# The key sums of an mLSTM block: from a rounded product onto four rows to fp32 products in four 32-column pieces

## Chip, cores and metric

One Trainium2 chip, one launch on 8 cores. Each core owns 256 of the 2,048 tokens, and no core talks to another. The metric is the device time of the slowest core in microseconds (us).

## What is computed

A decoder block: token mixing (an mLSTM and a gated linear attention, 4 heads each), memory cross-attention, an MLP, and RMSNorms between them. The part that matters here is the normaliser of the mLSTM state:

```python
wk = jnp.exp(g - m_new[..., None])[..., None] * kc
C_new = decay[..., None, None] * C + jnp.einsum('bhsd,bhse->bhde', wk, vc)
n_new = decay[..., None] * n + jnp.sum(wk, axis=2)
...
den = jnp.sum(s, axis=-1) + w_inter * jnp.einsum('bhtd,bhd->bht', qc, n)
```

`n` is, for each head, a decayed running sum over tokens of the weighted keys, 128 numbers for each of 4 heads.

## The kernel before

Each core walks over groups of 256 tokens (2 tiles of 128). Groups 0 to 6 are tokens ahead of its own and only build the state that its own tokens, group 7, start from. Large products are split into a rounded part and a remainder (`_hi`, `_lo`, type fp32r, TensorE's fast form) and run as three products (`three`, lines 1703 to 1707: hi x hi, hi x lo, lo x hi). Small ones run in plain fp32.

The work of each engine is written out by hand in the order of issue: five blocks for SyncE, GpSimd, ScalarE, VectorE and TensorE. Semaphores connect them. PSUM is four bank pairs; the list USES names for each use of a pair the pair and how often it is filled, and `filled`, `may_fill` and `read_out` are the waits that come from it. A pair's next use may be filled when the last has been read. Pair 2 carries, among others, `rbc{g}` and then `cols{g-1}` at the start of each group.

In the order of TensorE a group g from 2 to 6 is: `spread` (rbc, the row scales spread over partitions, line 1714), `gate_product` (lines 1725, 1726), `turn_weights(g-1)` (cols: the key weights by token, and the decays of the heads, lines 1829, 1832), keys 0 and 1 (`key_product`, K01), the turned keys of the group before (lines 1840, 1849), the GLA keys and decays (line 1793), keys 2 and 3 (K23), and `sums(g-1)`: G0, G1, H0 to H3, the products of keys with normalised rows, and last `n{g-1}`, the key sum (line 1819). Group 7 has no GLA key product between the turned keys and K23; behind it come the projections of the core's own tokens, first `MQ`, whose third column tile is put into a pair that VectorE must have emptied of H2.

VectorE's order in a group g: `rbc_out` (line 1137), the low halves of the rows (line 1283), the gates (lines 1150 to 1175), `conv_in` (u, line 1188), the low halves of the turned keys, the convolution taps (kc, line 1196), `weigh_keys` (ktw, line 1297: the turned keys times their weights, in fp32), the decays, taps again, then `add_gla`, `add_head` (px, line 1235) and last `add_keys(g-1)` (lines 1269 to 1277). In group 7 the splits of the MQ weights (w_lo, line 1383) stand between the four `add_head`.

The key sum itself: TensorE multiplies ones (128 rows x 4 columns, fp32r) with kt_hi and kt_lo, the two halves of ktw, 512 columns wide. All four output rows hold the same sums of all heads. `add_keys` adds them into nrow, a 4 x 512 view of stC, each row scaled by its own head's decay. After the last group `turn_sums(0)` transposes, for each head, a 4 x 128 piece of nrow (line 1980), and `turn_low(0)` copies from each the column of its own head into nst (line 1432).

ScalarE's `rows_squares` sums the squares of the rows; what it writes beside the sums is junk, and for the second tile this junk goes into ktw. `split_rows(g)` on ScalarE waits until `n{g-1}` is filled.

Of the kernel before, what the change touches and what calls it, by code (L numbers as in the profile page):

```python
# [18 lines left out]
F32 = mybir.dt.float32  # L19
F32R = mybir.dt.float32r  # L20
ACT = mybir.ActivationFunctionType
ALU = mybir.AluOpType
AX = mybir.AxisListType

P = 128
D = 1024
SEQ = 2048
CORES = 8
OWN = SEQ // CORES
G_OWN = CORES - 1  # L30
HALO = 4
WIDE = HALO + OWN
TILES = OWN // P
KT = D // P
COLS = 512
HEADS = 4
HD = 128
DK = 64
XHD = 256
MEM = 256  # L40
# [116 lines left out]
def program(nc, A, out):  # L157
    ctx = ExitStack()
    with ctx:
        def sb(name, shape, dt=F32, stack=None):  # L160
            return (stack or ctx).enter_context(nc.sbuf_tensor(name, shape, dt))
# [5 lines left out]
        ident = sb("ident", [P, P])  # L167
        causal = sb("causal", [P, P])
        ones = sb("ones", [P, P])
        sel4 = sb("sel4", [HEADS, HEADS, P])  # L170
        ones_r = sb("ones_r", [P, HEADS], F32R)
        gains = sb("gains", [P, 5, KT])
        conv_w = sb("conv_w", [P, CONV, KT])
        conv_b = sb("conv_b", [P, KT])
# [8 lines left out]
        xt_lo = sb("xt_lo", [P, KT, WIDE], F32R)  # L183
        ht_hi, ht_lo = xt_hi[:, :, 0:OWN], xt_lo[:, :, 0:OWN]
        xr = sb("xr", [P, TILES, D])
        tok = sb("tok", [P, TILES, D])
        group_rows = [tok, xr]
        u = sb("u", [P, HEADS, WIDE])
        kc = sb("kc", [P, HEADS, OWN])
        sg = sb("sg", [P, HEADS, OWN])  # L190
# [2 lines left out]
        decay = sb("decay", [P, 2, OWN])  # L193
        ekw = sb("ekw", [P, 2, OWN])
        rbc = sb("rbc", [P, 2, WIDE])
        mbc = sb("mbc", [P, MEM])
        gT = sb("gT", [G_ROWS, OWN])
        gates8 = sb("gates8", [R_F + HEADS, OWN])
        rows = sb("rows", [HEADS, 8, OWN])
# [1 line left out]
        small4 = sb("small4", [HEADS, 5])  # L201
        S_M, S_NP, S_PL, S_DEC = range(4)

        def dec_of(g):
            return small4[:, S_DEC + g % 2:S_DEC + g % 2 + 1]
# [7 lines left out]
        cols = sb("cols", [P, 20])  # L213
        bend = sb("bend", [P, 2])
        edec2 = [sb(f"edec{k}", [P, 2]) for k in range(2)]
        nst = sb("nst", [P, HEADS])
        stC = sb("stC", [P, HEADS, HD + 1])
        nrow = stC[0:HEADS].rearrange("p h n -> p (h n)")[:, 0:COLS]
        stS = sb("stS", [P, 2, HD])
        hss, hvar, hln, hy0, hy1, hscale = (sb(n, [P, 2, TILES, HEADS])  # L220
                                            for n in ("hss", "hvar", "hln", "hy0", "hy1", "hscale"))
# [15 lines left out]
        kt_hi = sb("kt_hi", [P, TILES, COLS], F32R, early)  # L237
        kt_lo = sb("kt_lo", [P, TILES, COLS], F32R, early)
        ktw = sb("ktw", [P, TILES, COLS], F32, early)
# [108 lines left out]
        def free_of(use):  # L348
            return pair_free[PAIR_OF[use]]

        def bank(use):
            return pair[PAIR_OF[use]]

        def both(use):

            return pair[PAIR_OF[use]][:].rearrange("p b n -> p (b n)")
# [12 lines left out]
        def over(view, shape):  # L369
            return view.to_broadcast(shape)  # L370
# [126 lines left out]
        def _(pool):  # L497
            link = chained(pool, pool_step)
# [13 lines left out]
            link(nc.gpsimd.memset(wg_raw[:], 0.0))  # L512
            link(nc.gpsimd.memset(ones[:], 1.0))
            link(nc.gpsimd.memset(rbc[:, 0, 0:HALO], 0.0))
            link(nc.gpsimd.memset(small4[:], 0.0))
            nc.gpsimd.memset(ones_r[:].bitcast(F32), 1.0).then_inc(const_made, 1)
            for to, col, n in ((R_I, C_MI, HEADS), (R_F, C_MF, HEADS), (R_A, C_GA, RANK)):
                pool.dma_start(wg_raw[:, :, to:to + n], A["w_in"][:, col:col + n].rearrange("(k p) n -> p k n", p=P))\
                    .then_inc(wg_in, 16)
# [117 lines left out]
        def _(act):  # L637
# [11 lines left out]
            def squares(src, junk):  # L649

                for i in range(TILES):
                    run(junk[i], src[:, i, :], ACT.Square, accum_out=ss[:, i:i + 1]).then_inc(norm_ss, 1)
# [26 lines left out]
            def rows_squares(g):  # L679
                if g:  # L680
                    act.wait_ge(rows_in[g % 2], 16 * (g // 2 + g % 2))
                else:
                    for half in range(2):
                        act.wait_ge(half_rows_in[half], 16)
                if g > 1:
                    act.wait_ge(kt_lo_ready, TILES * (g - 1))
                squares(group_rows[g % 2], [sg[:].rearrange("p h n -> p (h n)"), ktw[:].rearrange("p i n -> p (i n)")])

            def row_logs(g):

# [402 lines left out]
        def _(dve):  # L1093
# [175 lines left out]
            def add_keys(g):  # L1269
                use = f"n{g}"  # L1270
                filled(dve, use)
                new = bank(use)[0:HEADS, 0, :]
                if g == 0:
                    ins = copy(nrow, new)
                else:
                    ins = stt(out=nrow, in0=nrow, scalar=dec_of(g), in1=new, op0=ALU.mult, op1=ALU.add)
                ins.then_inc(free_of(use), 1)

            def split_rows(g):
# [146 lines left out]
            def turn_low(kt):  # L1426
                use = f"MT{kt}"
                dve.wait_ge(mt_hi_ready, kt + 1)
                if kt == 0:
                    own = both(use)[:, 6 * P:6 * P + HEADS * HEADS].rearrange("p (h k) -> p h k", k=HEADS)  # L1430
                    for h in range(HEADS):
                        copy(nst[:, h:h + 1], own[:, h, h:h + 1])
                tt(mt_lo[:, kt % 3, :], both(use)[:, 0:768], mt_hi[:, kt % 3, :].bitcast(F32), ALU.subtract)\
                    .then_inc(free_of(use), 1)

# [68 lines left out]
            split("GR", 2, 3)  # L1504
            level_sums(0, 1)
            filled(dve, "mbc")
            copy(mbc[:], bank("mbc")[:, 0, 0:MEM]).then_inc(free_of("mbc"), 1)
            split("GR", 3, 6)
            dve.wait_ge(m_exp, 3)
            filled(dve, "S0")  # L1510
# [59 lines left out]
            def km_scale(b):  # L1570

                for k in range(2):
                    use = f"WK{b}"
                    filled(dve, use, k + 1)
                    if b:
                        dve.wait_ge(km_lo_ready, k + 1)
                    tt(u[:, 2 * k:2 * k + 2, 0:MEM], by_tiles(bank(use)[:, k, :]),
                       over(mbc[:].unsqueeze(1), [P, 2, MEM]), ALU.mult).then_inc(free_of(use), 1)

            def add_rows(use, half):  # L1580
                for i in range(TILES):
# [113 lines left out]
        def _(pe):  # L1695
# [110 lines left out]
            def sums(g):  # L1806

                pe.wait_ge(xn_lo_ready, TILES * (g + 1))
                read_out(pe, f"gkT{g}", 2)
                sum_rows(f"G0{g}", gt_hi, gt_lo, slice(0, P))  # L1810
                sum_rows(f"G1{g}", gt_hi, gt_lo, slice(P, 2 * P))
                pe.wait_ge(kt_lo_ready, TILES * (g + 1))
                for h in range(HEADS):
                    sum_rows(f"H{h}{g}", kt_hi, kt_lo, slice(h * HD, (h + 1) * HD))
                use = f"n{g}"
                may_fill(use)
                for i in range(TILES):
                    for k, right in enumerate((kt_hi, kt_lo)):
                        ins = mm(bank(use)[0:HEADS, 0, :], ones_r[:], right[:, i, :],
                                 start=(i == 0 and k == 0), stop=(i == TILES - 1 and k == 1))  # L1820
                ins.then_inc(full_of(use), 1)

            def turn_weights(g):
# [147 lines left out]
            def turn_sums(kt):  # L1971

                use = f"MT{kt}"
                may_fill(use)
                for k, j in enumerate((2, 3, 4, 5, 0, 1)):
                    ins = transpose(both(use)[:, k * P:(k + 1) * P], px[:, j, kt * P:(kt + 1) * P], ident[:])  # L1976
                if kt == 0:
                    for h in range(HEADS):
                        at = 6 * P + HEADS * h
                        ins = transpose(both(use)[:, at:at + HEADS], nrow[:, h * HD:(h + 1) * HD],  # L1980
                                        ident[0:HEADS, 0:HEADS])
                ins.then_inc(full_of(use), 1)


# [274 lines left out]
```

## Time and profile before

| | us |
|---|---|
| median of 3 runs | 747.85 (747.71 to 748.15) |
| the profiled execution | 747.73 |
| its span, slowest core (core 7) | 746.0 |
| spans of the 8 cores | 742.8 to 746.0 |
| TensorE busy | 729.4 (98%) |
| VectorE busy | 535.5 (72%) |
| ScalarE busy | 425.6 (57%) |
| GpSimd busy | 123.5 (17%) |

The profile is of one execution, on its slowest core. PE is TensorE's matmul, PEld its weight load, DVE is VectorE, ACT ScalarE, POOL GpSimd. An fp32 product stands in it as two records of the same line (two passes), an fp32r product as one. Durations of matmuls overlap, since they are pipelined: the pitch from one start to the next is what a matmul costs. The mean granted clock of TensorE is 0.994 on this core.

### The profile page before, as it was taken

The numbers are of one execution on the slowest core, as the hardware profiler recorded it, in microseconds if no ns is written. First come the engines' busy times: TensorE is split into PE (matmuls) and PEld (weight loads), VectorE is DVE, ScalarE is ACT, GpSimd is POOL, SyncE is SP. The second block draws the span as 40 slices with busy tenths as digits, with TensorE's granted clock in tenths as the row PEclk, the third lists the DMA queues.
The fourth block names the chain that finished last, engine by engine and source line by source line (L and its number), as shares of the span: only waits on it lengthen the run. The fifth ranks groups of instructions, "written<-read, shape, count | busy, mean of one in ns | idle before, by whom it ended". The sixth has DMA issues, their size and how long they took to land.

```text
span 746.0 us, 12378 instructions; the slowest of 8 cores (742.8 to 746.0 us)
## 1 busy us (share of the span) xinstructions
PE 729.4 (98%) x4928; PEld 661.9 (89%) x4928; DVE 535.5 (72%) x929; ACT 425.6 (57%) x757; POOL 123.5 (17%) x185
## 2 busy tenths in 40 slices
PE   7999899999999999999999999999999999999996
PEld 7998798989898988899988898998889998899985
DVE  2789587877787878986559887677666866666554
ACT  4676764544535454555566566666556755655552
POOL 6001323141415130800720001000000000000000
PEclk9999999999999999999999999999999999999999
DMA  8284415021653204163353335554565566666641
GB/s 215 78 39 78 68 49 95 21 58 57 34 82 48 68 2 170 50 176 114 87 179 95 115 125 193 172 174 123 181 172 170 182 188 194 181 191 196 194 145 56
DMA packets 47865, 89.74 MB, mean 120 GB/s; under 512 B 3360, under 2 KB 10672, under 8 KB 47680
## 3 DMA queue, kind: packets, MB, share of 16 engines
q1 hardware_dynamic: 46896, 87.21, 44.3%
q0 software_dynamic: 768, 1.74, 0.9%
q8 instruction: 39, 0.64, 0.3%
q14 instruction: 18, 0.15, 0.1%
q10 hardware_dynamic: 144, 0.00, 0.0%
HBM read 87.89 MB, written 1.05 MB: 119 GB/s over the span
## 4 chain that ended last, share of the span: by engine, by line
PE 56%; DVE 4%; ACT 0%; issue 0%; DVEq 0%
PE pair L1705 17%; PE pair L1706 17%; PE pair L1707 17%; DVE kc L1196 1%; PE pair L1961 1%; DVE px L1235 1%; PE pair L1976 1%; PE pair L2046 1%; DVE w_lo L1383 1%; PE pair L2125 0%; PE pair L2033 0%; PE pair L2106 0%; PE pair L2105 0%; ACT rows L641 0%; PE pair L2082 0%; PE pair L2120 0%
## 5 line engine op out<-in xcount | busy, mean ns | idle before, releaser
L1383 DVE SCALAR_TENSOR_TENSOR w_lo<-raw,gains,w_hi 128x512 fp32r<-128x512 f32 x176 | 130.9, 776 | 47.0 <-ACT w_hi L641 46.7
L641 ACT ACTIVATE w_hi<-raw,gains 128x512 fp32r<-128x512 f32 x176 | 121.5, 721 | 60.7 <-PE pair L1707 59.6
L1705 PE MATMUL pair<-xt_hi,w_hi 128*128 128x256 f32 (+1 forms) x384 | 108.1, 281 | 0.5 <-DVE px L1235 0.4
L1706 PE MATMUL pair<-xt_lo,w_hi 128*128 128x256 f32 (+1 forms) x384 | 108.0, 281 | 0.0
L1707 PE MATMUL pair<-xt_hi,w_lo 128*128 128x256 f32 (+1 forms) x384 | 107.7, 281 | 0.0
L1381 DVE TENSOR_TENSOR w_lo<-raw,w_hi 128x512 fp32r<-128x512 f32 x80 | 55.0, 692 | 48.7 <-ACT w_hi L641 48.7
L641 ACT ACTIVATE w_hi<-raw 128x512 fp32r<-128x512 f32 x80 | 50.4, 633 | 54.8 <-PE pair L1707 54.8
L1705 PE MATMUL pair<-xt_hi,wk_hi 128*128 128x260 f32 x256 | 76.0, 297 | 5.1 <-DVE wk_lo L1125 4.5
L1707 PE MATMUL pair<-xt_hi,wk_lo 128*128 128x260 f32 x256 | 73.9, 289 | 0.0
L1706 PE MATMUL pair<-xt_lo,wk_hi 128*128 128x260 f32 x256 | 73.8, 288 | 0.0
L1705 PEld LDWEIGHTS pair<-xt_hi,w_hi 128*128 128x128 f32 x384 | 72.3, 188 | 1.2 <-DVE px L1235 0.6
L1706 PEld LDWEIGHTS pair<-xt_lo,w_hi 128*128 128x128 f32 x384 | 72.2, 188 | 0.3
L1707 PEld LDWEIGHTS pair<-xt_hi,w_lo 128*128 128x128 f32 x384 | 72.4, 188 | 0.0
L1705 PEld LDWEIGHTS pair<-xt_hi,wk_hi 128*128 128x128 f32 x256 | 49.8, 194 | 6.2 <-DVE wk_lo L1125 4.3
L1196 DVE SCALAR_TENSOR_TENSOR kc<-u,conv_w,kc 128x256 f32<-128x256 f32 x96 | 46.6, 518 | 5.6 <-ACT kc L641 4.0
L1705 PE MATMUL pair<-w_hi,hid_hi 128*128 128x512 f32 x128 | 49.8, 389 | 0.0
L1706 PE MATMUL pair<-w_lo,hid_hi 128*128 128x512 f32 x128 | 49.8, 389 | 0.0
L1707 PE MATMUL pair<-w_hi,hid_lo 128*128 128x512 f32 x128 | 49.8, 389 | 0.0
L1706 PEld LDWEIGHTS pair<-xt_lo,wk_hi 128*128 128x128 f32 x256 | 49.5, 194 | 0.2
L1707 PEld LDWEIGHTS pair<-xt_hi,wk_lo 128*128 128x128 f32 x256 | 49.7, 194 | 0.0
L1235 DVE SCALAR_TENSOR_TENSOR px<-px,cols,pair 128x1024 f32<-128x1024 f32 x24 | 30.6, 1276 | 18.2 <-PE pair L1707 18.2
L1705 PE MATMUL pair<-xn_hi,kt_hi 128*128 128x512 f32 x112 | 43.6, 389 | 0.0
(356 smaller groups left out, 1881.5 us busy)
## 6 DMA issues: line engine op xcount, KB each, us to landing
raw<-in_w SPq DMA_DIRECT2D x64, 512.0 KB, 4.8
raw<-in_w_in SPq DMA_DIRECT2D x27, 512.0 KB, 4.6
raw<-in_xt SPq DMA_DIRECT2D x24, 260.0 KB, 8.1
xr<-in_xrows SPq DMA_DIRECT2D x4, 1024.0 KB, 7.0
raw<-in_wk_x SPq DMA_DIRECT2D x8, 512.0 KB, 4.9
raw<-in_w_out SPq DMA_DIRECT2D x8, 512.0 KB, 5.3
raw<-in_wq_x SPq DMA_DIRECT2D x8, 512.0 KB, 4.8
raw<-in_wv_x SPq DMA_DIRECT2D x8, 512.0 KB, 4.9
```

What stands on the lines that cost most here:

```text
L641: return nc.scalar.activation(to, src, func, **kw)
L1196: ins = stt(out=to[:, i, :], in0=u[:, i, 1 + j:1 + j + OWN], scalar=conv_w[:, j, kt0 + i:kt0 + i + 1], in1=to[:, i, :], op0=ALU.mult, op1= ...
L1235: stt(out=px[:, j, :], in0=px[:, j, :], scalar=scale, in1=both(use), op0=ALU.mult, op1=ALU.add)\
L1381: ins = tt(w_lo[:, n % RING, :], src, hi, ALU.subtract)
L1383: ins = stt(out=w_lo[:, n % RING, :], in0=src, scalar=gains[:, gain, kt:kt + 1], in1=hi, op0=ALU.mult, op1=ALU.subtract)
L1705: mm(dst, left_hi, right_hi, start=start, stop=False, skip_group_check=True)
L1706: mm(dst, left_hi, right_lo, start=False, stop=False, skip_group_check=True)
L1707: return mm(dst, left_lo, right_hi, start=False, stop=stop, skip_group_check=True)
L1961: ins = transpose(bank(use)[:, t // 2, (t % 2) * OWN + i * P:(t % 2) * OWN + (i + 1) * P], src[:, i, kt * P:(kt + 1) * P], ident[:])
L1976: ins = transpose(both(use)[:, k * P:(k + 1) * P], px[:, j, kt * P:(kt + 1) * P], ident[:])
L2046: ins = mm(dst, z, z, start=True, stop=True)
```

## The change

The key sum is made from ktw in fp32 instead of kt_hi and kt_lo. For each tile and head there is one product: ones (128 rows x 32 columns) with the head's 128 columns of ktw, into partitions 32h to 32h + 31 of the bank. So each head has its own 32 partitions, all with the same 128 sums. The second tile is added in the bank. nrow becomes a 128 x 128 view of stC. `add_keys` takes one instruction of 32 x 128 for each head (one copy of 128 x 128 for group 0), with the decay from cols, where it stands on all partitions. One transpose of the whole nrow replaces the four small ones, and one copy of every 32nd column the four copies. ones_r and its memset go; since ktw is now read by TensorE, the junk of the squares goes to a new tile, squared, whose last 256 columns are mbc later.

```diff
-        ones_r = sb("ones_r", [P, HEADS], F32R)
+        squared = sb("squared", [P, D])
-        mbc = sb("mbc", [P, MEM])
+        mbc = squared[:, D - MEM:]
-        nrow = stC[0:HEADS].rearrange("p h n -> p (h n)")[:, 0:COLS]
+        nrow = stC[:].rearrange("p h n -> p (h n)")[:, 0:HD]
...
-            link(nc.gpsimd.memset(small4[:], 0.0))
-            nc.gpsimd.memset(ones_r[:].bitcast(F32), 1.0).then_inc(const_made, 1)
+            nc.gpsimd.memset(small4[:], 0.0).then_inc(const_made, 1)
...
-                squares(group_rows[g % 2], [sg[:].rearrange("p h n -> p (h n)"), ktw[:].rearrange("p i n -> p (i n)")])
+                squares(group_rows[g % 2], [sg[:].rearrange("p h n -> p (h n)"), squared[:]])
...
             def add_keys(g):
                 use = f"n{g}"
                 filled(dve, use)
-                new = bank(use)[0:HEADS, 0, :]
                 if g == 0:
-                    ins = copy(nrow, new)
+                    ins = copy(nrow, bank(use)[:, 0, 0:HD])
                 else:
-                    ins = stt(out=nrow, in0=nrow, scalar=dec_of(g), in1=new, op0=ALU.mult, op1=ALU.add)
+                    for h in range(HEADS):
+                        at = slice(h * QUARTER, (h + 1) * QUARTER)
+                        ins = stt(out=nrow[at], in0=nrow[at], scalar=cols[at, 8 + h:9 + h], in1=bank(use)[at, 0, 0:HD],
+                                  op0=ALU.mult, op1=ALU.add)
...
                 if kt == 0:
-                    own = both(use)[:, 6 * P:6 * P + HEADS * HEADS].rearrange("p (h k) -> p h k", k=HEADS)
-                    for h in range(HEADS):
-                        copy(nst[:, h:h + 1], own[:, h, h:h + 1])
+                    copy(nst[:], both(use)[:, 6 * P:7 * P].rearrange("p (h n) -> p h n", h=HEADS)[:, :, 0])
...
                 for i in range(TILES):
-                    for k, right in enumerate((kt_hi, kt_lo)):
-                        ins = mm(bank(use)[0:HEADS, 0, :], ones_r[:], right[:, i, :],
-                                 start=(i == 0 and k == 0), stop=(i == TILES - 1 and k == 1))
+                    for h in range(HEADS):
+                        ins = mm(bank(use)[h * QUARTER:(h + 1) * QUARTER, 0, 0:HD], ones[:, 0:QUARTER],
+                                 ktw[:, i, h * HD:(h + 1) * HD], start=(i == 0), stop=(i == TILES - 1),
+                                 skip_group_check=True)
...
                 if kt == 0:
-                    for h in range(HEADS):
-                        at = 6 * P + HEADS * h
-                        ins = transpose(both(use)[:, at:at + HEADS], nrow[:, h * HD:(h + 1) * HD],
-                                        ident[0:HEADS, 0:HEADS])
+                    ins = transpose(both(use)[:, 6 * P:7 * P], nrow, ident[:])
```

QUARTER is 32, P is 128, TILES 2, HEADS 4, HD 128.

## Rows read from the trace of the kernel before

**Rows 1.** The page, first part: busy time of each engine, share, instructions

```profile
PE 729.4 (98%) x4928; PEld 661.9 (89%) x4928; DVE 535.5 (72%) x929; ACT 425.6 (57%) x757; POOL 123.5 (17%) x185
```

**Rows 2.** Busy time in stretches: start:end, length, busy us (and instructions) by engine, clock

```profile
77.00:117.00 40.00, 38.07 (x243) 34.35 (x242) 26.90 (x52) 26.56 (x45) 15.51 (x14) 0.96 0.35 62
...
237.00:277.00 40.00, 40.00 (x263) 36.26 (x262) 31.53 (x57) 19.97 (x37) 12.24 (x18) 1.00 0.22 48
```

**Rows 3.** Timeline of TensorE: start, length, line, tiles; in brackets the idle time before

```profile
79.87 0.35 PE L1725 MATMUL pair<-xt_hi,wg 128*128 128x256 f32 x1 [0.44 <-POOL xt_lo L536]
...
293.35 0.39 PE L1705 MATMUL pair<-xt_hi,wk_hi 128*128 128x260 f32 x1 [0.55 <-DVE u L1188]
...
317.80 0.39 PE L1705 MATMUL pair<-xt_hi,w_hi 128*128 128x260 f32 x1 [0.38 <-DVE px L1235]
```

**Rows 4.** Timeline of VectorE behind the sums of group 5

```profile
280.98 1.28 DVE L1235 SCALAR_TENSOR_TENSOR px<-px,cols,pair 128x1024 f32<-128x1024 f32 x1 [1.44 <-PE pair L1707]
...
282.17 0.73 DVE L1276 SCALAR_TENSOR_TENSOR stC<-stC,small,pair 4x512 f32<-4x512 f32 x1
...
282.90 0.41 DVE L1137 COPY rbc<-pair 128x256 f32<-128x256 f32 x1
...
286.19 0.84 DVE L1154 TENSOR_TENSOR gates<-gT 4x256 f32<-4x256 f32 x2
```

**Rows 5.** The chain of waits, last group: start, length, what

```profile
287.07 0.92 ACT rows L641 x2
...
292.69 0.60 DVE u L1188
...
316.55 1.21 DVE px L1235
```

**Rows 6.** Timeline of TensorE: first product of n5, and the one behind it

```profile
280.77 0.40 PE L1819 MATMUL pair<-kt_hi,ones_r 128*4 128x512 f32 x1
...
281.70 0.61 PE L1714 MATMUL pair<-diag,ones 128*128 128x128 f32 x4
```

**Rows 7.** Timeline of TensorE around the level products of one call

```profile
391.35 0.39 PE L1707 MATMUL pair<-w_hi,xt_lo 128*128 128x512 f32 x1
...
391.67 0.92 PE L2046 MATMUL pair<-Z 64*64 64x64 f32 x26
...
393.61 0.39 PE L1706 MATMUL pair<-w_lo,xt_hi 128*128 128x512 f32 x1
```

**Rows 8.** The chain of waits: fp32 products, a whole array and two row pieces

```profile
407.19 0.89 PE pair L2086 x8
...
426.74 0.65 PE pair L2120 x8
```

**Rows 9.** Timeline of VectorE: two 128x128 instructions behind each other

```profile
391.86 0.35 DVE L1481 SCALAR_TENSOR_TENSOR e<-pair,cols,causal 128x128 f32<-128x128 f32 x1 [2.62 <-ACT sg L641]
...
392.13 0.34 DVE L1483 TENSOR_SCALAR e<-pair,cols 128x128 f32<-128x128 f32 x1
```

**Rows 10.** Timeline of VectorE, then of TensorE, in group 6: rbc copy, turned weights

```profile
243.22 0.41 DVE L1137 COPY rbc<-pair 128x256 f32<-128x256 f32 x1
...
244.44 0.28 PE L1829 MATMUL pair<-ident,rows 4*128 4x4 f32 x2
```

**Rows 11.** The chain of waits: transposes for the first feature tile

```profile
328.85 0.66 PE pair L1976 x6
...
329.50 0.34 PE pair L1980 x4
```

**Rows 12.** A wait of TensorE; then stretches, the column behind POOL is the clock

```profile
20.05 0.58 PE L1705 MATMUL pair<-xt_hi,wk_hi 128*128 128x260 f32 x1 [1.95 <-DVE wk_lo L1125]
...
20.00:30.00 10.00, 9.95 (x70) 9.95 (x71) 5.92 (x14) 5.60 (x13) 1.85 (x2) 0.83 0.29 99
...
84.00:88.00 4.00, 4.00 (x23) 3.85 (x22) 3.04 (x4) 1.86 (x2) 0.00 (x0) 0.62 0.81 87
...
290.00:294.00 4.00, 3.45 (x27) 3.06 (x26) 3.86 (x9) 1.28 (x4) 0.00 (x0) 1.00 0.99 314
```

More of the change, by code:

```diff
@@ L29 @@
 OWN = SEQ // CORES
+QUARTER = 32
 G_OWN = CORES - 1
@@ L1506, in _ @@
             filled(dve, "mbc")
-            copy(mbc[:], bank("mbc")[:, 0, 0:MEM]).then_inc(free_of("mbc"), 1)
+            copy(mbc, bank("mbc")[:, 0, 0:MEM]).then_inc(free_of("mbc"), 1)
             split("GR", 3, 6)
@@ L1577, in km_scale @@
                     tt(u[:, 2 * k:2 * k + 2, 0:MEM], by_tiles(bank(use)[:, k, :]),
-                       over(mbc[:].unsqueeze(1), [P, 2, MEM]), ALU.mult).then_inc(free_of(use), 1)
+                       over(mbc.unsqueeze(1), [P, 2, MEM]), ALU.mult).then_inc(free_of(use), 1)
             def add_rows(use, half):
```

## The prediction, made before the changed kernel was timed

> **What bounds the kernel now.** The page's first part comes first: TensorE is busy 98% of the span [rows 1]. The table by stretches says where the rest lies: from 117 us on, every group of 40 us is full, while the stretch from 77 to 117 us holds 1.93 us of idle time [rows 2]. Then TensorE's own timeline: four waits for GpSimd's low halves between 79 and 84 us, the first of them in the rows, one of 0.55 us at 293.35 us for VectorE's u (line 1188), and one of 0.38 us at 317.80 us for VectorE's px [rows 3]. The last two have one cause. VectorE picks up the last head sum of group 5 at 280.98 us and is then never free: add_keys(5), rbc, xn_lo, the gates [rows 4]; the chain of waits goes on through ScalarE's rows and VectorE's u, kc and px to 317.8 us [rows 5]. So five uses of the key sum, n1 to n5, stand in a stretch where TensorE is the bound or nearly so, but behind n5 VectorE is the bound, for 37 us. That decides which part of the change is paid.
>
> **TensorE, one use.** Now a use is 2 tiles x 2 halves = 4 products of 512 columns, from 280.77 to 281.70 us: 0.93 us, 0.23 us each [rows 6]. Afterwards it is 2 x 4 = 8 fp32 products of 128 columns with 32-column weights. An fp32 product runs as two passes in the records, and eight passes of 128 columns take 0.89 us, 0.11 each [rows 8], of which 0.107 are two steps a column at 2.4 GHz (granted clock 1.00): 16 passes. No row shows four column pieces. The nearest is the level products: two 64-column pieces, 56 passes (192 and 32 records in the whole kernel, over four such calls). From the end of the 512-column product before (391.35 + 0.23 = 391.58) to where the next would have started undisturbed (393.61 - 0.23 = 393.38) is 1.80 us [rows 7]. A pass of 64 columns is half of one of 128, 0.053 us, so 28 pairs are 1.48 us: the two pieces run fully beside each other, and 0.32 us goes for entering and leaving the split array. If four pieces run beside each other, a use is 4 x 0.107 + 0.32 = 0.75 us, 0.18 less. If none does, it is 16 x 0.107 + 0.32 = 2.03 us, 1.10 more. I take the first: lines 2120's 8 passes of 128 columns come as four for the upper rows, then four for the lower, and take 0.65 us, entering included, where program order would let only one pair overlap, 7 x 0.107 = 0.75 us and more [rows 8]; so the engine starts passes of another piece ahead of ones that stand four before it.
>
> The Trainium skill, page "TensorE: Matmul & The Clock Gate", Part 3 (Packing small matmuls), says that matmuls start and end strictly in program order. By it the sum would be that of the first rival. The row of line 2120 doesn't agree with it: 0.65 us for eight passes is less than program order allows there.
>
> **VectorE, one use.** add_keys(g) is one instruction of 4x512, 0.66 us from its start to the next one's [rows 4]. It becomes four of 32x128. Nearest in size are the 128x128 ones of line 1481: 0.34 us each, 0.26 apart [rows 9]. But those start at the same partition, while these start at 0, 32, 64 and 96. The pair of line 1154, which writes from partition 0 and then 32, takes 0.84 us for two of the size of the rbc copy, which takes 0.41: no overlap, 0.02 between [rows 4]. So 4 x 0.36 = 1.44 us, 0.78 more than now. The other end is 4 x 0.26 = 1.04, 0.38 more. I take 0.78. The Trainium skill, page "VectorE: DVE Perf Modes", section "Two Vector instructions with no wait between them", has a rule on this: an instruction whose operands start in another group of 32 partitions than the one before is held until all earlier ones are done; by it the sum keeps 0.78, without it 0.38.
>
> **What waits for it.** Behind add_keys VectorE copies rbc, and that frees the bank pair in which TensorE puts cols. In group 6 the copy ends at 243.63 us and TensorE starts the turn of the weights at 244.44 [rows 10]; with 0.04 us for the hand-over, 0.77 us of slack. VectorE comes 0.78 later and TensorE 0.18 earlier: TensorE now waits some 0.2 us here, and n1 to n4 bring nothing. With the weight load after a wait uncovered, I put each of these four groups at +0.05: +0.2. Behind n5 the same delay stands on VectorE's chain [rows 4, 5] and is paid once in full: +0.78, and the stall at 293 us grows from 0.55 to about 1.3 us. n6 ends ahead of the wait at 317.80 us: its 0.18 only lengthens that wait. n0 stands ahead of the four waits for GpSimd, which don't move: nothing, and a longer n0 would be hidden there up to 1.9 us.
>
> **The turn of the sums** (kt = 0) has four small transposes, 0.34 us with their change of the array's mode, behind six of 0.11 [rows 11]. One whole transpose takes 0.11: -0.23 us, in a stretch without a wait. VectorE's four copies of one column there become one; no one waits for them.
>
> **At nothing:** the memset of ones_r (GpSimd at 3 us; its reader needs the constants at 21 us; uncovered 0.1 us); ScalarE's squares write to another tile of the same size and keep their waits, mbc moves into that tile; the last add_keys has 7 us before its reader; the DMA queues are not touched, and the first add_keys copy falls into the waits at 80 us.
>
> **Sum:** 4 x 0.05 + 0.78 - 0.23 = +0.75 us. The profiled execution took 747.73 us with a span of 746.0; the median of three is 747.85, which agrees. 747.85 + 0.75 = 748.6 us. A measurement of this kernel can tell about 0.2%, 1.5 us, from no change: this is no change that can be told.
>
> **Rivals.** (1) Passes start in program order. Then a head's second pass runs beside the next head's first only: 9 steps of 0.107 = 0.96 us and 0.32 make 1.28, 0.35 more than now. TensorE then comes late enough not to wait for VectorE: 4 x 0.35 + 0.78 - 0.23 = +1.95, 749.8 us, slower. For it: the page's rule; against it: line 2120. (2) The pieces don't run beside each other, so the change doesn't do what it says: 4 x 1.10, and behind n5 VectorE gets the sums 0.6 us after it is free (282.17), so 0.6 + 0.78 on its chain, less 0.23: +5.5, 753.4 us, slower. It decides from the point where a use takes longer than 1.3 us. Against it: the level products. (3) TensorE's clock. Where the four waits of 80 to 84 us add up to 1.9 us, the granted clock was 0.62 from 84 to 88 us, a fall to the lower of its two levels (1.2 instead of 2.4 GHz) for part of it; after a wait of 1.95 us at 20 us it was 0.83 in that stretch, and with 0.55 us at 293 it stayed at 1.00 [rows 12]. A stall of 1.3 us, behind 1.3 us of transposes, may do it. It would cost 0.38 x 4 = 1.5 us, of which the wait at 317.80 (0.38 + 0.18) hides 0.56: 748.6 + 0.9 = 749.5 us, slower. (4) VectorE's four are not held (+0.38), TensorE has no wait at the weights and keeps its 0.18 four times: -0.72 + 0.38 - 0.23 = -0.57, 747.3 us.
>
> **Numbers.** The forecast 0.42; rival 1 0.17; rival 2 0.10; rival 3 0.18; rival 4 0.13. The range runs from 747.0, a little under rival 4, to 750.6, over rivals 1 and 3 with some of their unknowns added up, and leaves out rival 2 and a little at either side. Slower by over 0.2% (from 749.35): nearly all of rivals 1 and 3, all of rival 2, 0.37. Faster (under 746.35) needs rival 4 and an array that is entered and left for free (0.32 x 4 more): 0.06. Within: 0.57.
>
> **What would show it.** In the profile after: the time from the first product of a use to the next line's (0.75, 1.28 or 2.03 us) and how many passes start at one time; the pitch of the four VectorE instructions (0.36 or 0.26); a new wait of TensorE of some 0.2 us ahead of the turned weights in groups 3 to 7; the waits at 293 us (1.3 against 0.55) and 317.8 us (0.55 against 0.38); one transpose of 0.11 behind the six; the granted clock behind 293 us. I am wrong if the groups of 40 us change in length by more than 0.2 us, or if VectorE's chain from 281 us on is not 0.8 us longer.

## The result, and the profile after

The changed kernel takes 750.83 us, median of 5 runs (750.48 to 751.34), where the kernel before, run beside it, took 747.85 (746.58 to 748.76): the ratio is 1.0039, interval 1.0025 to 1.0052. That is 3.0 us or 0.4% slower. The forecast was 748.6 with a range to 750.6. The profiled execution took 751.31 us with a span of 749.6 on its slowest core, core 5. In a few executions of the experiments one die ran slow throughout; ratios, intervals, counts of executions and the median of e9 leave these out, the other medians are of all executions.

**Each core, and TensorE's clock.** The first view to read is the list of spans and mean granted clocks by core.

```profile
core 5: 749.6 us, clock 0.987
core 6: 743.4 us, clock 0.995
```

Core 6 runs the same program as core 5 in 6.2 us less, at a higher mean clock. So before any edit is priced, these 3 us have to be split into what every core pays and what only some do.

**The edited parts.** TensorE's timeline of core 5 around one use of the key sum, to be held against [rows 6]: start, length, line, tiles.

```profile
280.63 0.39 PE L1707 MATMUL pair<-xn_hi,kt_lo 128*128 128x512 f32 x1
...
280.95 0.64 PE L1819 MATMUL pair<-ktw,ones 128*32 128x128 f32 x16
...
281.52 0.71 PE L1714 MATMUL pair<-diag,ones 128*128 128x128 f32 x4
...
282.19 0.29 PE L1726 MATMUL pair<-xt_lo,wg 128*128 128x256 f32 x1
```

And the same timeline cut to the 0.07 us from 280.90:

```profile
280.95 0.32 PE L1819 MATMUL pair<-ktw,ones 128*32 128x128 f32 x4
```

And in the kernel before, the second gate product behind the use:

```profile
282.26 0.28 PE L1726 MATMUL pair<-xt_lo,wg 128*128 128x256 f32 x1
```

Sixteen passes of 128 columns lie in 0.57 us, and four of them start within this 0.07 us: four column pieces work beside each other. The product before starts at 280.63 and would let the next one start at 280.86, 0.23 later; the first piece comes 0.09 after that. The line behind the use (1714) now takes 0.47 us up to the first gate product where it took 0.36. From where the use could start to the second gate product it was 1.49 us (280.77 to 282.26) and is 1.33 (280.86 to 282.19): 0.16 less, where 0.18 was forecast.

VectorE's timeline behind the sums of group 5, to be held against [rows 4]:

```profile
281.06 1.28 DVE L1235 SCALAR_TENSOR_TENSOR px<-px,cols,pair 128x1024 f32<-128x1024 f32 x1 [1.44 <-PE pair L1707]
...
282.25 1.41 DVE L1277 SCALAR_TENSOR_TENSOR stC<-stC,cols,pair 32x128 f32<-32x128 f32 x4
...
283.70 0.17 DVE L1135 COPY rbc<-rbc 128x4 f32<-128x4 f32 x1
...
283.88 0.42 DVE L1137 COPY rbc<-pair 128x256 f32<-128x256 f32 x1
```

The small copy of line 1135 in the kernel before, to whose start the 0.66 us of the prediction run:

```profile
282.83 0.15 DVE L1135 COPY rbc<-rbc 128x4 f32<-128x4 f32 x1
```

From the start of px to the start of the rbc copy (line 1137) it was 1.92 us (280.98 to 282.90) and is 2.82 (281.06 to 283.88): 0.90 longer, not 0.78. The four instructions take 1.41 us, and two copies behind them are held too: the small copy at 283.70 begins 0.04 us after their end, where a 128 x 128 instruction in one of the experiments below lets it begin 0.08 before its own end, and the large copy comes 0.18 after the small one instead of 0.07.

TensorE's waits, the view that groups them: engine and line, what was waited for, us in total, times, longest.

```profile
PE pair L1705 <- DVE u L1188: 1.3, 1, 1.3
PE pair L1830 <- DVE rbc L1137: 1.1, 5, 0.2
PE pair L1705 <- DVE px L1235: 0.6, 1, 0.6
```

The second row is new: five waits, one behind each of n1 to n5, in front of the turned weights. The first was 0.55 us [rows 3], the last 0.38. The timeline shows one of the five and the two others:

```profile
283.87 0.28 PE L1726 MATMUL pair<-xt_lo,wg 128*128 128x256 f32 x1
284.36 0.28 PE L1830 MATMUL pair<-ident,rows 4*128 4x4 f32 x2 [0.21 <-DVE rbc L1137]
...
294.33 0.39 PE L1705 MATMUL pair<-xt_hi,wk_hi 128*128 128x260 f32 x1 [1.30 <-DVE u L1188]
...
318.79 0.39 PE L1705 MATMUL pair<-xt_hi,w_hi 128*128 128x260 f32 x1 [0.57 <-DVE px L1235]
```

The first two of these lines in the kernel before, which has no wait there:

```profile
283.92 0.28 PE L1726 MATMUL pair<-xt_lo,wg 128*128 128x256 f32 x1
284.12 0.28 PE L1829 MATMUL pair<-ident,rows 4*128 4x4 f32 x2
```

The turn of the sums, to be held against [rows 11], first after the change and then before it:

```profile
329.69 0.82 PE L1977 MATMUL pair<-ident,px 128*128 128x128 f32 x6
330.34 0.27 PE L1979 MATMUL pair<-ident,stC 128*128 128x128 f32 x1
330.37 0.37 PE L1705 MATMUL pair<-xt_hi,w_hi 128*128 128x256 f32 x1
```

```profile
328.69 0.82 PE L1976 MATMUL pair<-ident,px 128*128 128x128 f32 x6
329.44 0.41 PE L1980 MATMUL pair<-ident,stC 4*128 4x4 f32 x4
329.77 0.39 PE L1705 MATMUL pair<-xt_hi,w_hi 128*128 128x256 f32 x1
```

From the first transpose to the product behind the last it takes 0.68 us, and before it was 1.08: 0.40 less, not 0.23. The first small transpose began 0.75 us behind the first of the six, the whole one begins 0.65 behind it. The product behind came 0.33 us after the small ones began, and comes 0.03 after the whole one, where 0.11 was forecast.

**Checkpoints.** To see what every core pays, five starts were read from TensorE's timeline of each core: the turned weights of group 3 and of group 7, the first transpose of the turn of the sums, the four-row products of lines 2031/2033 (they spread rows of numbers over the partitions ahead of the level products), and the end. In us:

| | before | after |
|---|---|---|
| group, mean of groups 3 to 6 | 39.67 | 39.83 |
| turned weights of group 7 to the turn of the sums | 44.57 | 45.34 |
| turn of the sums to the columns of the own tokens | 55.94 | 55.53 |
| those columns to the four-row products | 3.54 | 3.54 |
| four-row products to the end, fastest core | 357.8 | 357.8 |
| turned weights of group 3 to the end, fastest core | 620.6 | 621.5 |

Within the first four lines all cores of a kernel agree to 0.05 us. The groups give 4 x 0.15 (39.83 less 39.675), the stretch from the turned weights of group 7 to the turn 0.77, the turn -0.41. The start of group 3 is 0.13 later on cores that nothing else disturbs. Together every core pays **+1.09 us**.

**The rest is TensorE's clock.** The fifth line of the table is for the fastest core. On the others the time from the four-row products to the end is either 357.8, or 359.3, or 360.8 us. The table by stretches of core 5 shows why; columns: stretch, length, busy us (and instructions) of PE, PEld, DVE, ACT, POOL, then the granted clock.

```profile
80.00:84.00 4.00, 3.18 (x15) 2.44 (x14) 0.62 (x1) 3.99 (x4) 1.93 (x2) 0.64 0.56 177
84.00:88.00 4.00, 4.00 (x19) 4.00 (x20) 3.67 (x7) 1.21 (x3) 0.00 (x0) 0.51 0.31 74
...
277.00:317.00 40.00, 38.49 (x254) 33.62 (x256) 35.41 (x58) 18.86 (x31) 16.34 (x30) 1.00 0.32 95
...
388.00:392.00 4.00, 4.00 (x17) 2.90 (x16) 1.84 (x3) 1.22 (x4) 0.00 (x0) 0.96 0.49 140
392.00:396.00 4.00, 4.00 (x59) 3.23 (x59) 3.55 (x13) 1.89 (x4) 0.00 (x0) 0.50 0.36 129
396.00:400.00 4.00, 4.00 (x20) 2.77 (x20) 3.93 (x7) 1.26 (x2) 0.00 (x0) 0.69 0.00 0
```

Two falls to the lower level, 1.2 GHz, lie in these stretches: from 81.1 to 87.9 us and from 391.7 to 398.5. The stretch of the second fall on core 6, which has neither:

```profile
392.00:396.00 4.00, 4.00 (x31) 3.12 (x30) 3.93 (x7) 2.66 (x6) 0.00 (x0) 1.00 0.00 0
```

What stands just ahead of the second fall, and what it does, is in core 5's timeline:

```profile
388.75 1.99 PE L2031 MATMUL pair<-rows,sel 4*128 4x256 f32 x8
...
391.25 0.40 PE L1707 MATMUL pair<-w_hi,xt_lo 128*128 128x512 f32 x1
...
392.14 0.63 PE L1707 MATMUL pair<-w_hi,xt_lo 128*128 128x512 f32 x1
392.70 1.61 PE L2044 MATMUL pair<-Z 64*64 64x64 f32 x28
```

Two microseconds of products with four rows of weights, 1 us of full ones, and then a 512-column product goes from 0.40 to 0.63 us in length and the level products from 0.92 for 26 passes [rows 7] to 1.61 for 28. The kernel before has this fall as well, but in its profiled execution only on cores 0 and 1, which reach group 3 at 121.1 and 120.0 us, earlier than the other six. Its slowest core reaches it at 125.40 and has no second fall:

| profiled execution, slowest core | turned weights of group 3 at | from there, undisturbed | fall behind the four-row products | span |
|---|---|---|---|---|
| before, core 7 | 125.40 | 620.6 | 0 | 746.0 |
| after, core 5 | 125.04 | 621.5 | 3.05 | 749.6 |

In the changed kernel seven of eight cores have the second fall, among them the five that reach group 3 late because of a fall at 80 us (cores 0, 1, 3, 4 and 5). The 3.6 us between the two spans are -0.4 of start, +0.9 of work and +3.05 of clock.

### The profile page after: what moved, and what is told of

It reads as the page before. It is cut to its first block, busy times and chain, and to the rows that moved or that the text cites. A ratio compares the mean times of both kernels' runs of the same rounds, so it can differ in the third digit from the quotient of the medians.

```text
span 749.6 us, 12554 instructions; the slowest of 8 cores (743.4 to 749.6 us)
## 1 busy us (share of the span) xinstructions
PE 732.3 (98%) x5009; PEld 664.3 (89%) x5009; DVE 536.7 (72%) x944; ACT 424.5 (57%) x757; POOL 123.5 (16%) x184
## 4 chain that ended last, share of the span: by engine, by line
PE 57%; DVE 4%; ACT 0%; issue 0%; DVEq 0%
PE pair L1705 17%; PE pair L1706 17%; PE pair L1707 17%; DVE kc L1196 1%; PE pair L1962 1%; PE pair L2044 1%; DVE px L1235 1%; PE pair L1977 1%; DVE w_lo L1385 1%; PE pair L2123 0%; PE pair L2031 0%; PE pair L2104 0%; PE pair L2103 0%; ACT rows L641 0%; PE pair L2080 0%; PE pair L2058 0%
## 5 line engine op out<-in xcount | busy, mean ns | idle before, releaser
L1706 PE MATMUL pair<-xn_lo,kt_hi 128*128 128x512 f32 x112 | 43.6, 389 | 0.0
```

Of the source, the lines that this page charges most:

```text
L1706: mm(dst, left_hi, right_lo, start=False, stop=False, skip_group_check=True)
```

## The experiments

Two theories stood after the result. **A**: the edited parts cost 1.1 us, and the rest comes from where the second fall of the clock strikes; anything else that moves the work by as much would do it too. **B**: the change itself costs 3 us, in work that the checkpoints miss or in falls that it brings along whatever the time. Some of the expectations set against A that falls are chance.

### e1: the kernel before once more

An unchanged copy, for the noise of the comparison.

> The kernel before, unchanged, profiled once more, so that all eight cores show again where TensorE's granted clock falls. Both theories: 747.9 us within the spread of the runs, ratio 1.000. Theory A (where the stage of the broadcast row maxima and level products, 384 to 392 us, stands in time behind the stall at 80 us decides whether the clock falls there again): of the cores with a fall at 80 to 88 us none, or at most one, has another fall at 384 to 398 us. Theory B (falls there are chance): cores with both appear, one to three of them.

748.01 us against 747.69: 1.0001 (0.999 to 1.0012). The checkpoints are those of the table above to 0.01 us. Single runs lie between 747.2 and 749.8, and the profiled one has second falls on cores 6 and 7 alone, which reach group 3 at 121.9 and 121.5 us and so end at 745.6 and 743.6. Core 6 ends 0.6 us ahead of the slowest core: on early cores the fall costs nothing here. The kernel is the same as before, but the fall is on other cores. No core has both falls, as A expected and chance did not.

### e2 and e3: the kernel before with more work for TensorE

```diff
                 may_fill(use)
+                if g == 3:
+                    for _ in range(5):
+                        mm(bank(use)[:, 0, :], kt_hi[:, 0, 0:P], kt_hi[:, 0, :], start=True, stop=True,
+                           skip_group_check=True)
```

Five products of 512 columns ahead of n3 whose result is overwritten, 5 x 0.23 = 1.16 us, and nothing of the change; e3 has fifteen, 3.5 us.

> The kernel before with 5 more whole-array products of 512 columns (0.23 us each, 1.16 us) ahead of the key sum of group 3, in a stretch where TensorE is the bound; nothing else changed, and the sums are computed as before. Theory A (the shift in time brings the clock falls of 80 and of 388 us onto the same cores, as the changed kernel shows on four cores): 747.9 + 1.2 + 1.5 to 2.5 = 750.5 to 751.5 us, with both falls on three or more cores. Theory B (falls are chance, or belong to something that the change itself does): 747.9 + 1.2 = 749.0 us, falls as before.

> The same with 15 more products, 3.5 us. Theory A does not say by itself that a longer shift is worse: in the profile before, the falls of one core start at distances from each other that look like multiples of one length, so that a shift of about that length should bring the cores back to the pattern of the kernel before: 747.9 + 3.5 = 751.4 us, nearly the same as with 1.2 us. If longer shifts only add up (falls more likely the later the stage): 747.9 + 3.5 + 2 = 753.4 us.

e2: 751.43 us, 1.0045 (1.003 to 1.0061). **1.16 us of work cost 3.7 us by the medians (base 747.69 us), 3.4 by the ratio.** That lies in A's range; chance had 749.0. The mean group grows by 0.28, which is 1.16 over four, and every other checkpoint stays. In the profile:

```profile
core 4: 749.9 us, clock 0.987
core 5: 742.7 us, clock 0.997
```

Cores 2 and 4 have both falls, where A expected three cores or more; core 3 has the second alone, and on the other five the stretch behind the four-row products is undisturbed. Core 4, in the table by stretches:

```profile
392.00:396.00 4.00, 4.00 (x59) 3.15 (x58) 3.20 (x13) 1.92 (x4) 0.00 (x0) 0.50 0.41 132
```

Core 4's span is 125.24 + 621.7 + 3.0 = 749.9, core 5's 120.97 + 621.7 = 742.7. Nothing of the change is in this kernel, and it loses at least as much as the changed one.

e3: 750.74 us, 1.0039 (1.0023 to 1.0055), which is 2.9 us for 3.5 us of work, where 751.4 was expected. More work than e2 has costs no more. In its profile the second fall is on cores 0 and 2, which reach group 3 at 120.5 and 120.1 us, and no late core has it.

### e4: one addition instead of four

```diff
-                    for h in range(HEADS):
...
+                    ins = stt(out=nrow, in0=nrow, scalar=cols[:, 12:13], in1=bank(use)[:, 0, 0:HD], op0=ALU.mult,
+                              op1=ALU.add)
...
+                mm(bank(use)[:, 0, 12:13], own4[:], dec_of(g), start=True, stop=True).then_inc(full_of(use), 1)
```

The changed kernel, but a small product of TensorE writes each head's decay onto the head's own 32 partitions of a thirteenth column, so that VectorE adds 128 x 128 at once.

> The changed kernel, but add_keys is one instruction of 128x128 again: the decay of each partition's own head comes by one more small fp32 product (4 rows, one column) into the bank of cols. Direct cost by the checkpoints of the profiles: VectorE 0.4 us less than the kernel before at the end of a group instead of 0.9 more, so no wait of TensorE ahead of the turned weights (per group 39.6 us instead of 39.83 and 39.68), the chain of the last group 0.4 shorter than before, the turn of the sums 0.41 shorter: about -1.3 us against the kernel before, 746.5 us. If four-piece products, not VectorE, cost the time, it stays at 749.5 or above. The clock theory A may add up to 2 us or take some away, since the stage at 388 us moves 2.4 us against the changed kernel: read the checkpoints first.

747.65 us, 0.9994 (0.9983 to 1.0006), where 746.5 was expected, with a group of 39.6 us. VectorE's timeline:

```profile
281.22 0.34 DVE L1278 SCALAR_TENSOR_TENSOR stC<-stC,cols,pair 128x128 f32<-128x128 f32 x1
281.48 0.16 DVE L1138 COPY rbc<-rbc 128x4 f32<-128x4 f32 x1
281.55 0.42 DVE L1140 COPY rbc<-pair 128x256 f32<-128x256 f32 x1
```

px to the rbc copy is now 1.53 us (280.02 to 281.55): 0.39 less than before, 1.29 less than with the four. The 0.21 us wait is gone, and the stretch from group 7 to the turn falls from 45.34 to 44.32. What was underrated is the extra product:

```profile
283.05 0.28 PE L1831 MATMUL pair<-ident,rows 4*128 4x4 f32 x2
283.19 0.36 PE L1834 MATMUL pair<-diag,ones 4*128 4x4 f32 x2
283.42 0.36 PE L1835 MATMUL pair<-small,own 4*128 4x1 f32 x2
283.70 0.39 PE L1706 MATMUL pair<-xt_hi,wk_hi 128*128 128x260 f32 x1
```

From the first of these lines to the projection it is 0.65 us, and 0.43 in the changed kernel (284.36 to 284.79): 0.22 us for one output column. It eats what the pieces and the missing wait give, so the group is 39.75. From group 3 to the end an undisturbed core needs 620.2 us, 0.4 less than before. The profiled execution took 749.15 us: its slowest core, 4, reached group 3 at 124.03 and then had a second fall that cost 3.2.

### e5 to e8: on a chip with another clock

On the chip of these four the granted clock was 0.81 in long stretches behind some 450 us in all four traces, in e6, e7 and e8 on some cores also ahead of the four-row products. The kernel before took 757.33 us there. So times say little, and only the checkpoints up to the four-row products and the falls behind these are used.

e5 lets GpSimd spread the decays, once per group behind cols, and add_keys take them from `own`:

```diff
+                    for h in range(HEADS):
+                        at = slice(h * QUARTER, (h + 1) * QUARTER)
+                        ins = nc.gpsimd.tensor_copy(own[at], cols[at, 8 + h:9 + h])
...
+                    ins = stt(out=nrow, in0=nrow, scalar=own[:], in1=bank(use)[:, 0, 0:HD], op0=ALU.mult, op1=ALU.add)
```

> The changed kernel with one add_keys of 128x128, where GpSimd, idle at that point, gathers each partition's own decay by four small copies; TensorE has nothing more to do than in the changed kernel. In the run with one more small product on TensorE a group took 39.75 us instead of 39.67: 0.16 less for the pieces, some 0.24 more for that product. Without it a group should be 39.5 us, the last group 0.2 to 0.4 shorter than before, the turn of the sums 0.41 shorter: from group 3 to the end 619.4 to 619.7 us on a core without a clock fall there, against 620.6 before and 621.5 in the changed kernel. Time 746.3 us if the clock falls stand as before; up to 2 us more if the shift brings them together. If the four pieces of TensorE were worth nothing, a group would stay at 39.67.

756.58 us, 0.998 (0.9962 to 0.9998). The group is 39.45, as expected to 0.05: 0.22 less than before and 0.38 less than after. Seven of its eight cores, all but core 1, have the falls at 80 and behind the four-row products.

e7 is the changed kernel without pieces: the eight products go into the same 32 partitions one behind the other, and one 32 x 512 addition takes the sums. It scales all heads with the decay of head 0; the other heads' own decays are left out.

```diff
-                        ins = mm(bank(use)[h * QUARTER:(h + 1) * QUARTER, 0, 0:HD], ones[:, 0:QUARTER],
...
+                        ins = mm(bank(use)[0:QUARTER, 0, h * HD:(h + 1) * HD], ones[:, 0:QUARTER],
```

> The eight fp32 products of a use all go to partitions 0 to 31, side by side in the bank, so they use one 32-column piece of the array one after the other; add_keys is one instruction of 32x512 and scales all heads with the decay of head 0 (this part of the computation is changed: the heads' own decays are left out of the key sums); the turn of the sums is four transposes of 32 rows. If the pieces run beside each other in the changed kernel, as its 0.57 us a use says, a use here takes 16 x 0.107 = 1.7 us and more, and a group 1.0 us more than before (40.7 us). If something else made the use short, such as fewer columns to load, it stays near 0.6.

One execution: 760.67 us against 757.33. TensorE's timeline:

```profile
283.03 1.94 PE L1817 MATMUL pair<-ktw,ones 128*32 128x128 f32 x16
284.89 0.71 PE L1712 MATMUL pair<-diag,ones 128*128 128x128 f32 x4
```

The same sixteen passes take 1.86 us up to the next line, where the four pieces take 0.57. The group is 40.77, 0.94 more than after. This is what rival 2 of the prediction would have looked like, and it shows what the pieces save: without them the fp32 form would be 1.1 us a group slower than the kernel before.

e6 and e8 are the changed kernel and the kernel before with 10 of e2's products, 2.3 us.

> The changed kernel with 10 whole-array products of 512 columns (2.3 us) ahead of the key sum of group 3. Theory A (the shift decides which cores have both clock falls; 1.2 us brought them together, 3.5 us took them apart again): 750.8 + 2.3 - 1.5 to 2 = 751.1 to 751.6 us, no core with both falls. Theory B (the changed kernel has more falls whatever the time): 750.8 + 2.3 = 753.1 us.

> The kernel before with 10 whole-array products of 512 columns (2.3 us) ahead of the key sum of group 3. Theory A, with both falls together at a shift of 1.2 us and apart at 0 and 3.5: at 2.3 us they should be coming apart, between 747.7 + 2.3 = 750.0 and 752.0 us. If the falls are chance and 1.2 us just met a bad set of runs: 750.0.

762.83 us, 1.0051 (1.0032 to 1.007), and 760.38 us, 1.0037 (1.0011 to 1.0063): the intervals overlap, and as times both are inconclusive. In e6's trace cores 0, 1, 4 and 5 have the second fall, and the first three of them both falls, where A expected none with both. All four had a stretch at 0.81 between 331 and 347 us, which makes them later; cores 6 and 7 had a shorter one and cores 2 and 3 none, and these four have no second fall. In e8 core 0 alone has it. e6 was repeated as e12.

### e9 and e10: the four-row products cut in two

```diff
-            output_gate(range(0, 2))
+            output_gate(range(0, 1))
...
+                if h == 2:
+                    output_gate(range(1, 2))
```

The four heads' four-row products stand two and two, with six full products between them (in e9 in the changed kernel, in e10 in the one before). If the second fall comes from them, it should go.

> The changed kernel with the four products of the row maxima (4 rows, 2 us in one piece at 388 us, behind which the clock falls on seven of its eight cores) cut into two and two, with the second slab of the output gate between them; they end at the same time as before. If the falls there are what the changed kernel loses beyond its 1.1 us of direct cost, they go or become few, and the time is about 749.0 us (750.8 less 1.5 to 2). If the loss is elsewhere: 750.8 us.

> The same cut in the kernel before. There the cores that set the time have no fall at 388 us, so the cut should bring nothing: 747.7 us, ratio 0.998 to 1.001. If falls there were a cost on every kernel, it would gain 1.5 to 2 us: 746 us.

The first of the two, in e9:

```profile
388.03 1.13 PE L2033 MATMUL pair<-rows,sel 4*128 4x256 f32 x4
...
390.35 0.39 PE L1707 MATMUL pair<-w_hi,xt_lo 128*128 128x512 f32 x1
390.67 1.12 PE L2033 MATMUL pair<-rows,sel 4*128 4x256 f32 x4
```

and the stretch behind them on core 1, the slowest:

```profile
392.00:396.00 4.00, 4.00 (x67) 3.22 (x67) 2.49 (x10) 2.63 (x6) 0.00 (x0) 1.00 0.58 207
```

No core has the second fall in e9 (seven of eight had it after the change), none in e10, and none in e11 below. e9 is 1.0007 (0.9997 to 1.0017) of the kernel before, e10 1.0007 (0.9994 to 1.002). e9's median is 749.4 (749.0 was expected) and e10's 749.28 (747.7 was expected), on a chip where the kernel before took 748.94 instead of 747.85. So with the cut the changed kernel is 0.5 us slower than the kernel before, where without it, on another chip, it was 3.0; it was not run without the cut on this chip. The cut is not free: from group 3 to the end an undisturbed core needs 0.4 us more. Between e9 and e10 the checkpoints still differ by the direct cost (621.9 against 620.9 us), which the intervals leave room for. That e10 gains nothing fits as well: before the change the slowest core had no second fall to lose. The cut also moves these products: in e9 the first of them starts 1.4 us earlier behind the turn of the sums (57.7 instead of 59.1 us). That this shift alone took the falls away is not ruled out by e9, as e12 below has none either.

### e11: GpSimd's decays and the cut together

e5's edit and e9's edit.

> The changed kernel with one add_keys of 128x128 (own decays gathered by GpSimd) and with the products of the row maxima cut in two. Checkpoints of the uncut one: a group 39.45 us against 39.67, the last group 44.35 against 44.57, the turn of the sums to the row turn 55.49 against 55.93. Five uses and both of these: -1.7 us. With the falls at 388 us gone: 746.0 us. If those falls stay, up to 748.

747.61 us, **0.9979 (0.997 to 0.9988)**, 1.6 us faster than the kernel before on a chip where that took 748.94; 746.0 was expected. Without the cut seven of eight cores had the second fall (e5), with it none. Group 39.45, group 7 to the turn 44.35, the turn to the columns 55.49; group 3 to the end 619.7, of which some 0.4 is the cut's price. VectorE's and GpSimd's timelines:

```profile
282.09 0.34 DVE L1289 SCALAR_TENSOR_TENSOR stC<-stC,own,pair 128x128 f32<-128x128 f32 x1
...
282.42 0.42 DVE L1150 COPY rbc<-pair 128x256 f32<-128x256 f32 x1
...
286.89 1.16 POOL L567 COPY own<-cols 32x1 f32<-32x1 f32 x4 [11.12 <-DVE cols L1157]
```

GpSimd's four copies come behind a wait of its own of 11.12 us. This version beats the kernel before; against the changed kernel there are only the two ratios from different chips, 0.9979 and 1.0039. From group 3 to the end the four pieces, the shorter VectorE chain and the one transpose, less the cut, give 0.9 us (620.6 less 619.7). The rest of the 1.6 is not accounted for, and the interval, 0.9 to 2.2 us, needs none of it.

### e12: the changed kernel with 2.3 us more

e6's kernel on the chip of e9 to e11.

> The changed kernel with 2.3 us of products ahead of the key sum of group 3, once more, since the chip of the first such run was slowed for long stretches in all kernels. Theory A: the shift takes the two falls apart again, 751.1 to 751.6 us and no core with both. Theory B: 750.8 + 2.3 = 753.1 us.

751.95 us, 1.0039 (1.0026 to 1.0052): the ratio of the changed kernel, with 2.3 us more work in it. From group 3 to the end it needs 623.5 us, 2.9 more than before, and 2.9 us is what it loses. In the profiled execution no core has the second fall. The median is 0.35 us over A's range, on a chip where the kernel before took 1.1 us more. Theory B asked for 753.1, a ratio of 1.007, which the interval excludes.

**The falls in all traces and executions.** Traces exist of one execution of each kernel, but mean granted clocks by core are on record for every one. In the traces of the chips other than that of e5 to e8, only cores with both the fall at 80 us and the second have a mean of 0.989 or less. The last two columns count the executions in which the slowest core has it:

| kernel | cores with the second fall in the trace | slowest core at 0.989 or less | of executions |
|---|---|---|---|
| before | 2 | - | - |
| before, beside e1 to e4 | - | 0 | 23 |
| before, beside e9 to e12 | - | 5 | 30 |
| after | 7 | 5 | 5 |
| e1, before again | 2 | 0 | 11 |
| e2, before + 1.16 us | 3 | 6 | 6 |
| e3, before + 3.5 us | 2 | 0 | 6 |
| e4, one addition | 1 | 1 | 10 |
| e9, after, cut | 0 | 1 | 7 |
| e10, before, cut | 0 | 0 | 12 |
| e11, GpSimd's decays, cut | 0 | 1 | 10 |
| e12, after + 2.3 us | 0 | 1 | 5 |

So in the changed kernel and in e2 the core that set the time had this mark of both falls in every execution, and in the others in few or none. A mean clock does not say where a core's falls lie, so this is a mark and no proof.

## Why the prediction was wrong

**What held.** Four pieces work beside each other: four passes start at one time, and 16 take 0.57 us, where in one piece they take 1.86 (e7). By the Trainium skill, page "TensorE: Matmul & The Clock Gate", Part 3 (Packing small matmuls), which has matmuls start and end strictly in program order, that could not be: the passes of one product, which stand next to each other, share a piece. The trace doesn't agree with it, though it does not name the piece of a pass, and 0.57 us is less than the 0.96 that rival 1 needs for the passes alone. So rival 1 is out, and rival 2 by e7's comparison. VectorE's four instructions are held at a pitch of 1.41 / 4 = 0.35 us (0.36 was forecast), so rival 4 is out; the Trainium skill, page "VectorE: DVE Perf Modes", section "Two Vector instructions with no wait between them", agrees: an instruction that starts in another group of 32 partitions is held there. A new wait of 0.21 us stands ahead of the turned weights, the stall at 293 us is 1.30 (1.3), the wait at 317.8 us is 0.57 (0.55), and n0 and n6 cost nothing that the checkpoints show. Neither of the two signs of being wrong came: the groups changed by less than 0.2 us, and VectorE's chain is longer by 0.8 and a little more. Both looked at the edited parts alone.

**Sizes that were off.** VectorE's chain is 0.90 longer, not 0.78: the four were priced, but not the copies behind them, which are held as well. That 0.12 comes again in each group. From the last gate product to the turned weights TensorE takes 0.49 us (283.87 to 284.36) where it took 0.20 (283.92 to 284.12), so a group is -0.16 + 0.29 = +0.13 by the timeline and +0.15 by the checkpoints, not +0.05. n1 to n4 so cost 0.13 + 3 x 0.15 = 0.58, where 0.20 stood. n5 costs 0.15 up to the turned weights of group 7 and 0.77 from there, 0.92, where 0.78 stood. The turn gives 0.41, not 0.23. The sum is 0.58 + 0.92 - 0.41 = +1.09, where +0.75 stood: 748.9 us, inside the range.

**The step that failed** is the one on the clock. Rival 3 looked for a fall in one place, behind the longer stall at 293 us, and priced it at 0.9 us. That did not happen: the clock from 277 to 317 us is 1.00. The fall that was paid, 3.05 us on the slowest core, lies at 391 us, in lines that the change doesn't touch. The sum took the profiled execution's clock as fixed and added microseconds to its span, though the span of the slowest core holds only those falls that this core happened to have; the kernel before had such a fall too (at 385.4 and 386.5 us), on two early cores, and that view of the other cores was never read. e2 shows that 1.16 us of work outside the change is enough to lose 3.4 to 3.7, e3 and e12 that more work need not lose more than itself, and e9 that the loss is gone with the four-row products cut in two.

**What stays open.** That the second fall's place and its meeting with a late core explain the profiled executions is worked out core by core, and the clocks of the other executions bear it out: 5 of 5 in the changed kernel, 6 of 6 in e2, 0 of 34 in the kernel before on e2's chip (23 and e1's 11). Why a shift of about 1 us brings the fall onto the late cores, why 2.3 us more takes it away again in e12 but not on four cores of e6, why e5 has it on seven cores and e4, whose groups are only 0.3 us longer, on one, and why an unchanged kernel has it on other cores each time, no run shows. The gap between +1.09 of work and 3.0 measured, 1.9 us, is put down to the falls by these counts, e2, e9 and e12; only for the profiled execution is it followed to the end.

## What to carry to other kernels

Read the granted clock of every core, not of the slowest alone, and note each fall with what stands before it: where a fall exists on early cores, about a microsecond of work ahead of it brought it onto the core that sets the time in two kernels here. A split into column pieces pays on TensorE, but look at what reads the result: four 32-partition instructions of VectorE took 1.41 us, one of 128 partitions 0.34, and the four held what followed them. Here GpSimd had the time to spread the factors, so that one instruction was enough. A comparison within 0.5% between two kernels needs a control like e2, the old kernel with as much idle work, before the difference is put down to the edit.

## What was not expected of the hardware

- An fp32 product with four rows of weights and one output column costs TensorE 0.22 us, as much as 512 columns of a full fp32r one (0.23).
- Four small transposes behind six whole ones cost 0.40 us more than one whole one.
- A fall of the clock behind 2 us of four-row products costs 1.5 or 3.0 us. With these products cut in two, for 0.4 us, none of 24 cores in three profiled executions has it. Without the cut it is on 7 of 8 in two kernels, but on none of 8 in two others (e7, e12).
